# RMSNorm statistics next to the residual updates, and the first layer's modulation in two parts

### What does this kernel compute?

```python
def trunk_layer(x, cond, ...):
    mod = jax.nn.silu(cond) @ w_mod + b_mod                  # 2048 -> 6*2048
    shift1, scale1, gate1, shift2, scale2, gate2 = split(mod)
    h = rms_norm(x, norm1_g) * (1 + scale1) + shift1
    q, k, v, u = split(h @ w_in)                             # 8 q heads, 2 k, 2 v, 16 column blocks of u
    q, k = rms_norm(q, q_norm_g), rms_norm(k, k_norm_g)      # then rotary
    attn = block_attention(q, keys, vals)
    glu = u[..., :1024] * sigmoid(u[..., 1024:])
    cv = silu(layer_norm(depthwise_conv(glu, conv_w, conv_b)))
    x = x + gate1 * (concat([attn, cv]) @ w_out)
    h2 = rms_norm(x, norm2_g) * (1 + scale2) + shift2
    x = x + gate2 * (square(relu(h2 @ w_ff1)) @ w_ff2)       # D_FF = 8192
```

### What was edited?

There are five edits. The statistics of a norm become `norm_stats_chunk`, which is called right behind the residual update of each chunk in the out-projection and in the last quarter of the second MLP matrix (layer 0's first norm calls it ahead of the modulation); `norm_apply` keeps the rest, with up to 12 modulation blocks between its chunks. The first weight block behind each norm is recorded as 16 operations, each of which waits for its own chunk of `hbuf` (`fine`). Layer 0 does 32 modulation blocks (shift and scale of the first norm) ahead of its first norm, and the other 64 in the GLU stage, four behind each weight block, in PSUM bank 5. `head_norm_rot` no longer copies its PSUM result to SBUF; the later multiply reads PSUM. `mod_finish` takes a range of columns.

```diff
@@ -201,7 +201,7 @@
         state["blk"] = i + 1
         return i % NBUF
 
-    def wblock(rhs_fn, rkeys, tag):
+    def wblock(rhs_fn, rkeys, tag, fine=False):
         order.append(tag)
         s = next_slot()
         w = wslots[s]
@@ -213,7 +213,11 @@
                 fns.append(lambda e, kc=kc, c=c: e.matmul(
                     ps[:, b0 + c, :], lhsT=w[:, kc * 128:(kc + 1) * 128], rhs=rhs_fn(kc, c),
                     start=(kc == 0), stop=(kc == 15)))
-        P.op("pe", fns, reads=[("w", s)] + list(rkeys), writes=kps2(b0))
+        if fine:
+            for kc in range(16):
+                P.op("pe", fns[2 * kc:2 * kc + 2], reads=[("w", s), rkeys[kc]], writes=kps2(b0))
+        else:
+            P.op("pe", fns, reads=[("w", s)] + list(rkeys), writes=kps2(b0))
         issue_wdma()
         return b0
 
@@ -236,24 +240,22 @@
     def alias_barrier(keys):
         P.op("act", lambda e: e.activation(out=junk[:, 1:2], in_=junk[:, 0:1], func=AF.Copy), reads=["junk"], writes=list(keys))
 
-    def rms_norm_to_h(a_t, modT, mb, shift0, hole=None):
-        for kc in range(16):
-            if hole is not None:
-                hole(kc)
-            sq, ksq = Tt[kc % 2], kT_[kc % 2]
-            P.op("act", lambda e, kc=kc, sq=sq: e.activation(out=sqv(sq), in_=xres[:, kc, :], func=AF.Square),
-                 reads=[("x", kc)], writes=ksq)
-            P.op("pe", [lambda e, kc=kc, c=c, sq=sq: e.matmul(
-                ps[:, 4 + c, :], lhsT=onesb[:], rhs=sqv(sq)[:, c * 512:(c + 1) * 512],
-                start=(kc == 0), stop=(kc == 15)) for c in range(2)],
-                reads=ksq + ["onesb"], writes=kps2(4))
+    def norm_stats_chunk(kc, sq, ksq):
+        P.op("act", lambda e: e.activation(out=sqv(sq), in_=xres[:, kc, :], func=AF.Square),
+             reads=[("x", kc)], writes=ksq)
+        P.op("pe", [lambda e, c=c: e.matmul(
+            ps[:, 4 + c, :], lhsT=onesb[:], rhs=sqv(sq)[:, c * 512:(c + 1) * 512],
+            start=(kc == 0), stop=(kc == 15)) for c in range(2)],
+            reads=ksq + ["onesb"], writes=kps2(4))
+
+    def norm_apply(a_t, modT, mb, shift0, hole=None):
         rstd, krstd = E[0], kE[0]
         P.op("act", lambda e: e.activation(out=rstd[:], in_=ps2(4), func=AF.Ln, scale=1.0 / D, bias=EPS),
              reads=kps2(4), writes=krstd)
         P.op("act", lambda e: e.activation(out=rstd[:], in_=rstd[:], func=AF.Exp, scale=-0.5), reads=krstd, writes=krstd)
         for kc in range(16):
             if hole is not None:
-                hole(16 + kc)
+                hole(kc)
             tmp, ktmp = Tt[2 + kc % 2], kT_[2 + kc % 2]
             P.op("dve", lambda e, kc=kc, tmp=tmp: e.tensor_tensor(out=tmp, in0=xres[:, kc, :], in1=rstd[:], op=ALU.mult),
                  reads=[("x", kc)] + krstd, writes=ktmp)
@@ -266,7 +268,6 @@
         raw, sq, kn, sw = Tt[0], Tt[1], Tt[2], Tt[3]
         kraw, ksq, kkn, ksw = kT_[0], kT_[1], kT_[2], kT_[3]
         rstd, krstd = E[0], kE[0]
-        P.op("act", lambda e: e.activation(out=raw, in_=ps2(b0), func=AF.Copy), reads=kps2(b0), writes=kraw)
         P.op("act", lambda e: e.activation(out=sqv(sq), in_=ps2(b0), func=AF.Square), reads=kps2(b0), writes=ksq)
         P.op("pe", [lambda e, c=c: e.matmul(ps[:, 4 + c, :], lhsT=onesb[:],
                                              rhs=sqv(sq)[:, c * 512:(c + 1) * 512], start=True, stop=True)
@@ -274,9 +275,9 @@
         P.op("act", lambda e: e.activation(out=rstd[:], in_=ps2(4), func=AF.Ln, scale=1.0 / HD, bias=EPS),
              reads=kps2(4), writes=krstd)
         P.op("act", lambda e: e.activation(out=rstd[:], in_=rstd[:], func=AF.Exp, scale=-0.5), reads=krstd, writes=krstd)
-        P.op("dve", lambda e: e.scalar_tensor_tensor(out=kn, in0=raw, scalar=lp[:, gcol:gcol + 1], op0=ALU.mult,
+        P.op("dve", lambda e: e.scalar_tensor_tensor(out=kn, in0=ps2(b0), scalar=lp[:, gcol:gcol + 1], op0=ALU.mult,
                                                       in1=rstd[:], op1=ALU.mult),
-             reads=kraw + krstd + ["lp"], writes=kkn)
+             reads=kps2(b0) + krstd + ["lp"], writes=kkn)
         if out_d is not None:
             P.dma("sp", lambda e: e.dma_start(out=out_d, in_=kn), reads=kkn, writes=[("out", id(out_d))])
         P.op("act", lambda e: e.activation(out=sw[0:64, :], in_=kn[64:128, :], func=AF.Copy), reads=kkn, writes=ksw)
@@ -295,7 +296,7 @@
                                             bias=lp[:, L_CB + g:L_CB + g + 1], scale=1.0),
              reads=kps2(6) + ["lp"], writes=[("big", g)])
 
-    def mod_block():
+    def mod_block(bank=7):
         ml, j = state["ml"], state["mj"]
         if ml >= depth or j >= 96:
             return False
@@ -305,28 +306,31 @@
         s_ = next_slot()
         w = wslots[s_]
         P.op("pe", [lambda e, kc=kc, j=j, w=w: e.matmul(
-            ps[:, 7, j:j + 1], lhsT=w[:, kc * 128:(kc + 1) * 128], rhs=sT[:, kc:kc + 1],
+            ps[:, bank, j:j + 1], lhsT=w[:, kc * 128:(kc + 1) * 128], rhs=sT[:, kc:kc + 1],
             start=(kc == 0), stop=(kc == 15)) for kc in range(16)],
-            reads=[("w", s_), "sT"], writes=[("ps", 7)])
+            reads=[("w", s_), "sT"], writes=[("ps", bank)])
         issue_wdma()
         state["mj"] = j + 1
         return True
 
-    def mod_finish():
+    def mod_finish(c0=0, c1=96, bank=7, last=True):
         ml = state["ml"]
-        assert state["mj"] == 96
+        assert state["mj"] == c1
...
+        if last:
+            state["ml"] = ml + 1
+            state["mj"] = 0
 
     class _Stop(Exception):
         pass
@@ -347,22 +351,30 @@
 
         chk(0)
         if l == 0:
-            while mod_block():
-                pass
-            mod_finish()
+            for kc in range(16):
+                norm_stats_chunk(kc, Tt[kc % 2], kT_[kc % 2])
+            for _ in range(32):
+                mod_block(7)
+            mod_finish(0, 32, 7, last=False)
         mb = l % 2
         modT, a1, a2 = modTs[mb], a1s[mb], a2s[mb]
         kmod = [("modT", mb)]
 
         chk(1)
-        rms_norm_to_h(a1, modT, mb, 0)
+        norm_apply(a1, modT, mb, 0)
 
         chk(2)
         h_rhs = lambda kc, c: hbuf[:, kc, c * 512:(c + 1) * 512]
         for g in range(8):
-            b0 = wblock(h_rhs, kH, ("in", l, 12 + g))
+            b0 = wblock(h_rhs, kH, ("in", l, 12 + g), fine=(g == 0))
+            if l == 0:
+                for _ in range(4):
+                    mod_block(5)
             P.op("act", lambda e, b0=b0: e.activation(out=Tt[0], in_=ps2(b0), func=AF.Copy), reads=kps2(b0), writes=kT_[0])
             b0 = wblock(h_rhs, kH, ("in", l, 20 + g))
+            if l == 0:
+                for _ in range(4):
+                    mod_block(5)
             P.op("act", lambda e, b0=b0: e.activation(out=Tt[1], in_=ps2(b0), func=AF.Sigmoid), reads=kps2(b0), writes=kT_[1])
             if g >= 1:
                 conv_group(l, g - 1)
@@ -378,6 +390,8 @@
                                                    scalar2=None, op0=ALU.mult), reads=["gbuf", "cst"], writes=["gbuf"])
             P.op("dve", lambda e: e.tensor_scalar(out=gbuf[:, 1:4, 0:15], in0=gbuf[:, 0:3, 256:271], scalar1=flag,
                                                    scalar2=None, op0=ALU.mult), reads=["gbuf", "cst"], writes=["gbuf"])
+        if l == 0:
+            mod_finish(32, 96, 5, last=True)
         chk(2.1)
         for kh in range(NKV):
             b0 = wblock(h_rhs, kH, ("in", l, 8 + kh))
@@ -486,15 +500,16 @@
                 out=xres[:, nchunk, :], in0=ps2(b0), scalar=modT[:, 32 + nchunk:33 + nchunk], op0=ALU.mult,
                 in1=xres[:, nchunk, :], op1=ALU.add),
                 reads=kps2(b0) + kmod + [("x", nchunk)], writes=[("x", nchunk)])
+            norm_stats_chunk(nchunk, Tt[nchunk % 2], kT_[nchunk % 2])
 
         chk(6)
         nxt = (l + 1 < depth)
         N2 = 12
-        rms_norm_to_h(a2, modT, mb, 48, hole=(lambda i: (i % 16) < N2 // 2 and mod_block()) if nxt else None)
+        norm_apply(a2, modT, mb, 48, hole=(lambda i: i < N2 and mod_block()) if nxt else None)
         nmain = 0
         for s in range(4):
             for j in range(16):
-                b0 = wblock(h_rhs, kH, ("ff1", l, s * 16 + j))
+                b0 = wblock(h_rhs, kH, ("ff1", l, s * 16 + j), fine=(s == 0 and j == 0))
                 t, kt_ = E[j % 2], kE[j % 2]
                 P.op("act", lambda e, b0=b0, t=t: e.activation(out=t[:], in_=ps2(b0), func=AF.Relu), reads=kps2(b0), writes=kt_)
                 P.op("act", lambda e, j=j, t=t: e.activation(out=hid(j), in_=t[:], func=AF.Square), reads=kt_, writes=[("big", j)])
@@ -508,6 +523,8 @@
                     out=xres[:, nchunk, :], in0=ps2(b0), scalar=modT[:, 80 + nchunk:81 + nchunk], op0=ALU.mult,
                     in1=xres[:, nchunk, :], op1=ALU.add),
                     reads=kps2(b0) + kmod + [("x", nchunk)], writes=[("x", nchunk)])
+                if s == 3 and nxt:
+                    norm_stats_chunk(nchunk, E[nchunk % 2][:], kE[nchunk % 2])
```

(17 more changed lines are left out.)

### What does the profiler show before the change?

One profiled execution on the slowest core, in us unless ns is written; L12 is line 12 of the kernel. 1 busy time (PEld: TensorE's weight loads), 2 busy tenths in 40 slices (PEclk: granted clock), 3 DMA queues, 4 the chain that ended last, 5 costly groups with the idle time before them and its releaser, 6 DMA issues.

```text
span 7065.2 us, 80364 instructions; the slowest of 8 cores (7049.4 to 7065.2 us)
## 1 busy us (share of the span) xinstructions
PE 6178.4 (87%) x32976; PEld 2752.8 (39%) x32976; DVE 1312.8 (19%) x963; ACT 1851.2 (26%) x2764; POOL 573.4 (8%) x1084
## 2 busy tenths in 40 slices
PE   1288798999989698999998969899998978899999
PEld 1133233444434233444443323344443432344444
DVE  0022421110022332000112242111002234200011
ACT  0023723101121482111013273301112148211111
POOL 1100001111100001111110000111110000000000
PEclk9999899999999898999999989899999989999999
DMA  9922037666642205666662202666664220344445
GB/s 194 163 36 51 11 57 117 121 121 120 120 78 42 42 11 97 120 121 121 121 120 42 51 17 42 116 116 121 122 119 90 41 50 1 54 75 75 78 75 110
DMA packets 164742, 596.80 MB, mean 84 GB/s; under 512 B 18208, under 2 KB 20384, under 8 KB 164256
## 3 DMA queue, kind: packets, MB, share of 16 engines
q0 software_dynamic: 156032, 564.20, 46.6%
q1 hardware_dynamic: 8352, 27.47, 1.1%
HBM read 1138.95 MB, written 16.78 MB: 164 GB/s over the span
## 4 chain that ended last, share of the span: by engine, by line
PE 75%; ACT 12%; DMA 5%; DVE 4%; issue 3%; ACTq 0%; DVEq 0%; POOL 0%; POOLq 0%
PE ps L213 66%; PE ps L290 6%; ACT big L452 6%; DMA w<-W 5%; PE ps L307 1%; ACT hbuf L260 1%; DVE big L258 1%; ACT big L244 1%; PE ps L246 1%; ACT big L270 1%; ACT big L269 1%; DVE big L277 1%; DVE big L285 0%; ACT big L282 0%; ACT e L276 0%
## 5 line engine op out<-in xcount | busy, mean ns | idle before, releaser
L213 PE MATMUL ps<-hbuf,w 128*128 128x512 bf16 x13824 | 3080.3, 384 | 189.2 <-ACT hbuf L260 170.4
L213 PEld LDWEIGHTS ps<-hbuf,w 128*128 128x128 bf16 x13824 | 1357.7, 99 | 1841.6 <-issue 279.8
L213 PE MATMUL ps<-big,w 128*128 128x512 bf16 x8192 | 1804.6, 381 | 35.8 <-ACT big L500 34.6
L213 PEld LDWEIGHTS ps<-big,w 128*128 128x128 bf16 x8192 | 794.4, 98 | 984.9 <-issue 58.1
L196 POOL DMA_DIRECT2D w<-W x1072 | 568.2, 530 | 6413.0 <-PE ps L213 4292.6
L499 ACT ACTIVATE e<-ps 128x1024 f32<-128x1024 f32 x256 | 262.1, 1024 | 2686.7 <-PE ps L213 2675.9
L507 DVE SCALAR_TENSOR_TENSOR xres<-ps,modT,xres 128x1024 f32<-128x1024 f32 x256 | 328.6, 1283 | 3386.1 <-PE ps L213 3367.8
L452 ACT ACTIVATE big<-ps,cstb 128x256 bf16<-128x256 f32 x1536 | 563.4, 644 | 5.1 <-PE ps L449 4.8
L307 PE MATMUL ps<-sT,w 128*128 128x1 bf16 x6144 | 209.2, 164 | 332.3 <-DMA w<-W 332.3
L290 PE MATMUL ps<-gbuf,diag 128*128 128x512 bf16 x1984 | 441.7, 382 | 0.0
L244 ACT ACTIVATE big<-xres 128x1024 bf16<-128x1024 f32 x128 | 126.0, 1045 | 1158.1 <-PE ps L246 737.5
(11 more groups left out here) (65 smaller groups left out, 1344.4 us busy)
## 6 DMA issues: line engine op xcount, KB each, us to landing
w<-W POOLq DMA_DIRECT2D x1072, 512.0 KB, 6.1
xres<-xT SPq DMA_DIRECT2D x16, 512.0 KB, 23.3
yT<-xres SPq DMA_DIRECT2D x16, 512.0 KB, 6.4
nk<-big SPq DMA_DIRECT2D x8, 512.0 KB, 2.6
nv<-big SPq DMA_DIRECT2D x8, 512.0 KB, 6.5
kT<-ck POOLq DMA_DIRECT2D x4, 256.0 KB, 6.8
vtok<-cv POOLq DMA_DIRECT2D x4, 256.0 KB, 3.4
rotb<-rot SPq DMA_DIRECT2D x1, 1024.0 KB, 32.6
```

The source lines that it names most:

```text
L213: fns.append(lambda e, kc=kc, c=c: e.matmul(ps[:, b0 + c, :], lhsT=w[:, kc * 128:(kc + 1) * 128], rhs=rhs_fn(kc, c), start=(kc == 0), stop ...
```

### What were the times without the change?

| what | value |
|---|---|
| time, median of 2 runs | 7842.48 us (7664.08 and 8020.87) |
| the profiled execution's own time | 7066.77 us |
| its span, slowest of 8 cores | 7065.2 us (7049.4 to 7065.2) |
| mean granted TensorE clock | 0.956 to 0.958 on all cores |
| TensorE matmul busy | 6178.4 us, 87% |
| ScalarE busy | 1851.2 us, 26% |
| VectorE busy | 1312.8 us, 19% |
| DMA, mean | 84 GB/s |

### What happened to the run time?

The edit cost 2.5% of the run time.

The changed kernel is slower. Measured in turn with the kernel before, it took 1.025 of its time (95% interval 1.022 to 1.028); the profiled execution took 7246.9 us with a span of 7245.3 us, against 7066.8 and 7065.2 us: 180 us more. The forecast was 7880 us on a base of 7842 us, that is 1.005.

What follows compares the result with a forecast made beforehand. Outside its edges the kernel was taken as bound by TensorE. Statistics and norms plus 235 us, layer 0 minus 115, heads minus 85: +35 us on 7,066 us, +0.5%, or 7880 us scaled to the timed median, range 7580 to 8090 us.

Steps and rivals of the forecast that it cites:

- The step in the loops: Out-projection and last MLP quarter: TensorE waits about 2.65 us, sums 0.6 us; 3.3 us a chunk, 370 us in all.
- its clock: Same loops: the gaps lower TensorE's granted clock, which adds a little; 20 us by the reflection.
- a stretch of 12 us at clock 0.67: Earlier kernel's statistics pass: cited as a stretch with such gaps where clock 0.67 was granted.
- What the removed passes gave back: Seven norms: no separate statistics pass, first block overlaps the apply; 25 us each, 19 us in three, 155 us together.
- a first product 220 us sooner: Layer 0's start: with 32 modulation blocks first, `hbuf` is ready near 160 us, 220 us sooner.
- 100 us given back in the GLU stage: Layer 0's GLU stage: the other 64 modulation blocks load there and return 100 us, leaving net minus 115 us.
- the estimate of 40 us for a group: Layer 0's GLU stage: each group loads ten blocks through four slots, taking 40 us instead of 27.
- The heads: q and k heads: without the copy the cycle falls from 11.4 to about 9.0 us, minus 85 us over 40 heads.
- The reason given: q and k heads: the ScalarE-VectorE chain begins only when the last head's final add has freed the copy's tile.
- The likeliest case: Whole kernel: time within 2% of before, chance 0.54.
- The counter-case: Gaps cost only 3.3 us, GLU stage absorbs half its added loads: 2.2% faster, 7670 us; over 2% faster had 0.19.

### Why the forecast had the mechanism and missed the size

**The main cause.** The forecast was +0.5%, and +2.5% was measured. The change puts the column sum of each chunk's square between two weight blocks of TensorE's in-order stream, and TensorE stands while VectorE updates the residual and ScalarE squares it. The seven loops that do this, the four out-projections and the last quarters of the second MLP matrix in three layers, grew by 234.3 + 214.0 = 448 us. With the same instructions and only the sum recorded one block later, the kernel took 6835 us instead of 7247, and 0.968 of the kernel before. With the statistics edit alone, the kernel before took 7407 us instead of 7065; the changed kernel with that edit alone undone took 6863 us. The three agree: this edit costs, and the others together gain about 200 us.

**The step in the loops, right; its clock, wrong.** The forecast had 3.3 us more a chunk, 370 us in all, out of 1.28 us update, 1.05 us square, hand-overs and 0.6 us sum. Measured were 10.30 - 6.90 = 3.40 us, 357 us over the 105 steps between first and last updates. The forecast then added 20 us for a lower clock, without a working. Measured: 448 - 357 = 91 us. After some of the gaps of 2.8 us and more TensorE was granted its lower level (1.2 GHz), and a block took 7.9 to 9.4 us instead of 6.92 us; the mean grant was 0.95 in layer 0's out-projection, and 0.85 in its last MLP quarter, where the kernel before had 1.00. The forecast had leaned on a stretch of 12 us at clock 0.67 in the statistics pass of the kernel before "with such gaps". It has none: TensorE waited 0.35 to 0.75 us for squares there, behind waits of 3.69, 2.05 and 2.28 us for loads. Two lines of its timeline:

```profile
1058.65 0.57 PE L307 MATMUL ps<-sT,w 128*128 128x1 bf16 x16 [2.28 <-DMA w<-W]
...
1061.39 1.96 PE L246 MATMUL ps<-big,onesb 128*128 128x512 bf16 x4 [0.44 <-ACT big L244]
```

The Trainium skill, "TensorE: Matmul & The Clock Gate", section "Loop structure matters more than you think", shows a loop that waits long for a DMA ahead of every matmul and so runs cold; the trace shows the same with shorter waits for another engine. This term is the second-largest share of the miss.

**What the removed passes gave back, somewhat too high.** The forecast had 155 us for the separate statistics passes of seven norms and for the first weight block behind each, which now starts chunk by chunk. Measured were 40.7 us ahead of the first weight block in layers 1 to 3, 21.9 us in that block, and 62.1 us at the second norms, together 125 us. With the passes put back into the changed kernel, the second norms lost only 4 to 7 us in the three layers that compute modulation blocks there, and 11 us in the last, which computes none: the 12 modulation blocks behind the out-projection wait for their loads wherever they stand (TensorE was busy 6.75 of the 34 us behind layer 0's out-projection). With the statistics moved alone, on the kernel before, the second norms gained 12 to 17 us in those three layers and 11 us in the last, so in those three the moved statistics and the first block's chunkwise start partly save the same time.

**Layer 0, the largest miss.** The forecast was a first product 220 us sooner, because only 32 of the 96 modulation blocks stand ahead of it, and 100 us given back in the GLU stage by the other 64, net 115 us. The first half held (210 us). The stage gave back 169 us, net 41 us. The step that failed was the estimate of 40 us for a group (two projection blocks, eight modulation blocks, a convolution): measured were 48 to 51 us, and in the two groups up to the first convolution the chain of waits goes through loads for 10.0, 10.3, 9.1 and 6.7 us. Four slots hold a projection block and three modulation blocks; they come free together and are filled together, and the first load lands 6.3 us later. TensorE meets that trip twice a group, and the gaps lowered its clock to a mean of 0.81, which makes a convolution 15.8 us instead of 13.45. Without the loads of these 64 blocks the stage took 228 us; with a fifth slot, 315 us instead of 378 us. With the modulation whole at the start the kernel took 1.031 of before instead of 1.025, so the split is still worth about 35 us.

**The heads, a little too low.** The forecast had 9.0 us a head without the copy, and 85 us in all; measured were 8.77 us and 104 us. The forecast's own cycle would give 40 times 11.4 - 9.0 = 2.4 us, 96 us, so most of this miss is a slip in its sum. The reason given, that the copy's tile was freed only by the last head's final add, holds: the kernel before with only its statistics moved kept the copy, and kept 115 us of waits for the head's square, where the kernels without the copy show 51.2 us. The copy was not taken out by itself.

**The sum.** Forecast 390 - 155 - 115 - 85 = +35 us. Measured 448 - 125 - 41 - 104 + 1 = +179 us. Of the 144 us between them, 74 us are layer 0, 58 us the loops (71 us of clock, less 13 us of a step that is counted 105 and not 112 times), 30 us the passes, and -19 us the heads. The range held the measured ratio (1.025 of 7842 us is 8039 us), but that is the luck of a wide range: it ran from -3.3% to +3.2% because two timed runs lay 4.6% apart, and not because of any term. The likeliest case, with a chance of 0.54, was a change within 2%, and the kernel is slower by more, which had 0.27. The counter-case, a kernel 2.2% faster because the gaps cost nothing beyond the wait and the GLU stage absorbs half of its loads, was wrong in both conditions: the clock cost 91 us, and the stage absorbed less than was forecast. Nor do its own terms give 2.2%: 35 - 20 - 50 = -35 us is 0.5%.

### What carries over to other kernels?

A matmul that depends on another engine's answer to the block just finished belongs one block later in TensorE's stream: here the same instructions took about 410 us less that way. A separate pass whose removal gives back 13 us is no match for 16 steps that each grow by 3.4 us, so price the wait per step before the pass that goes. When small blocks with their own loads are put between large ones, count how many slots are refilled during a large block, and not only the mean rate of the loads: here a fifth slot took 63 us off a stage of 378 us.

### What did the runs show of the hardware beyond that?

The granted clock fell at times in loops with gaps of 2.79 us in every 10.3 us (mean 0.95; ten of the 15 blocks of layer 0's out-projection still took the full-clock 6.92 us), and more so in the last MLP quarter, with gaps of 2.75 to 3.2 us (mean 0.85). Gaps of 1.26 us in every 8.77 us between q heads left it at 1.00. In the profile of the kernel with the modulation whole at the start, cores 6 and 7 ran 230 us of dense matmuls at 0.81, while cores 4 and 5 of the same die were granted 1.00 in that stretch, with the same program.
